# Three elementwise passes of each recurrence head computed by GpSimd instead of VectorE

**Profile.** The page is one execution under the profiler, slowest core; times in us unless marked ns, Lnnn a source line. Parts: engine busy times, 40 slices in busy tenths (PEclk is TensorE's granted clock), DMA queues, the critical chain, the costliest instruction groups (busy, mean ns, idle before and its releaser), DMA issues.

```text
span 1190.9 us, 24466 instructions
## 1 busy us (share of the span) xinstructions
PE 1165.3 (98%) x9910; PEld 1126.4 (95%) x9910; DVE 815.0 (68%) x1497; ACT 509.7 (43%) x852; POOL 179.8 (15%) x152
## 2 busy tenths in 40 slices
PE   9999999999999999999999999999999999999997
PEld 8998889999888999999999999999999999999996
DVE  6995777668886566899537863686458744786547
ACT  5411212346855456765314541454125521554336
POOL 5210000100000345100210021001200020001265
PEclk9999999999999999999999999999999999999998
DMA  8441233536344412211462128221731265122603
GB/s 300 113 129 51 84 86 122 180 91 195 119 128 169 172 37 88 92 37 47 127 239 91 38 65 293 91 56 55 249 126 55 56 201 179 50 57 60 207 21 124
DMA packets 84816, 139.33 MB, mean 117 GB/s; under 512 B 26360, under 2 KB 52504, under 8 KB 84696
## 3 DMA queue, kind: packets, MB, share of 16 engines
q1 hardware_dynamic: 84704, 137.77, 35.7%
HBM read 97.89 MB, written 40.03 MB: 116 GB/s over the span
## 4 chain that ended last, share of the span: by engine, by line
PE 81%; DVE 10%; ACT 3%; issue 2%; DMA 1%; SPq 1%; POOL 0%; POOLq 0%; ACTq 0%; DVEq 0%
PE psum L1995 31%; PE psum L1967 15%; PE psum L1678 12%; PE psum L1697 6%; PE psum L2078 6%; PE psum L1755 3%; PE psum L1667 2%; DVE R L2614 1%; PE psum L1808 1%; PE psum L1790 1%; DVE QK L2413 1%; PE psum L1874 1%; PE psum L1803 1%; DMA raw<-in_w_up 1%; PE psum L1875 1%
## 5 line engine op out<-in xcount | busy, mean ns | idle before, releaser
L1995 PE MATMUL psum<-XH,wh 128*128 128x258 f32 x640 | 181.4, 283 | 2.7 <-DVE TR L2619 1.5
L1995 PE MATMUL psum<-XH,wl 128*128 128x258 f32 x640 | 181.0, 283 | 0.0
L1995 PE MATMUL psum<-TR,wh 128*128 128x258 f32 x640 | 180.9, 283 | 0.0
L1995 PE MATMUL psum<-XL,wh 128*128 128x258 f32 x640 | 179.8, 282 | 0.0
L1608 POOL TENSOR_TENSOR wl<-raw,wh 128x512 fp32r<-128x512 f32 (+2 forms) x36 | 57.7, 1608 | 567.4 <-ACT wh L1279 556.7
L1995 PEld LDWEIGHTS psum<-XH,wh 128*128 128x128 f32 x640 | 121.0, 189 | 3.4 <-issue 3.4
L1967 PE MATMUL psum<-AH,wl 128*128 128x344 f32 x384 | 123.1, 320 | 0.0
L1967 PE MATMUL psum<-AL,wh 128*128 128x344 f32 x384 | 123.1, 320 | 0.0
L1967 PE MATMUL psum<-AH,wh 128*128 128x344 f32 x384 | 122.9, 320 | 0.0
L1995 PEld LDWEIGHTS psum<-XL,wh 128*128 128x128 f32 x640 | 121.5, 190 | 0.0
L1995 PEld LDWEIGHTS psum<-XH,wl 128*128 128x128 f32 x640 | 120.9, 189 | 0.0
(11 more groups left out here) (414 smaller groups left out, 2799.0 us busy)
## 6 DMA issues: line engine op xcount, KB each, us to landing
raw<-in_w_up SPq DMA_DIRECT2D x44, 512.0 KB, 4.0
ub<-rscr SPq DMA_DIRECT2D x16, 516.0 KB, 5.2
rscr<-ub SPq DMA_DIRECT2D x16, 516.0 KB, 3.0
raw<-in_w_dn SPq DMA_DIRECT2D x32, 256.0 KB, 3.2
raw<-in_w_units SPq DMA_DIRECT2D x15, 512.0 KB, 4.5
fscr<-st SPq DMA_DIRECT2D x10, 516.0 KB, 3.0
R<-in_xT SPq DMA_DIRECT2D x8, 516.0 KB, 6.4
RS<-rscr SPq DMA_DIRECT2D x8, 516.0 KB, 4.4
```

The source lines that it names most:

```text
L1995: ins = nc.tensor.matmul(psum[:, bank, 0:QW], a[:, k * P:(k + 1) * P], x, start=(start and p_ == 0), stop=(stop and p_ == 2), skip_group_c ...
```

**Starting point.**

| | before |
|---|---|
| time, median of 3 | 1191.01 us |
| the profiled execution: its time, its span | 1192.59 us, 1190.9 us |
| TensorE matmuls, busy | 1165.3 us (98%) |
| VectorE, busy | 815.0 us (68%) |
| ScalarE, busy | 509.7 us (43%) |
| GpSimd, busy | 179.8 us (15%) |
| mean granted clock of TensorE | 0.995 |
| chain that ended last | TensorE 81%, VectorE 10%, ScalarE 3% |
| VectorE, gate scaling L2390, median of 4 | 0.81 us |
| GpSimd, subtraction of two 128x1024 operands L1531, mean of 9 | 2.43 us |

**Computes.**

```python
f = lb32 + (1.0 - lb32) * jax.nn.sigmoid(fz32)
log_f = jnp.log(jnp.maximum(f, F_FLOOR))
k = (1.0 - lb32) * jax.nn.sigmoid(-fz32)
...
scores = jnp.einsum('bthd,btshd,bshd->btsh', qc, decay, kc)
o = (jnp.einsum('btsh,bshe->bthe', scores, vc)
     + jnp.einsum('bthd,bhde->bthe', qc * jnp.exp(b), S))
```

**Patch.** The two scalings and the floor of each head are issued by GpSimd, in the same order, as soon as the head's sigmoids are done; for head 0 they come behind the clearing of the state tiles. VectorE waits for the floored gates where it took the floor itself, and for the keys where it first reads them.

```diff
+            def clear_states():
+                pool.wait_ge(ys_out, 16 * HEADS)
+                pool.wait_ge(s5_out, 16 * HEADS)
+                me(pool.memset(SC[0][:, :, :], 0.0))
+                me(pool.memset(SC[1][:, :, :], 0.0))
+                me(pool.memset(DG[:, :, :], 0.0))
+                me(pool.memset(S_all[:, 0, :], 0.0), consts)
+
+            def hp_a(h):
+                f = FZ[h % 2]
+                pool.wait_ge(sig_done, h + 1)
+                me(pool.tensor_scalar(K[h % 2][:, :], K[h % 2][:, :], oml[:, h:h + 1], None, ALU.mult), kf_ready)
+                me(pool.tensor_scalar(f[:, :], f[:, :], oml[:, h:h + 1], lb[:, h:h + 1], ALU.mult, ALU.add))
+                me.sync()
+                me(pool.tensor_scalar(f[:, :], f[:, :], F_FLOOR, None, ALU.max), ff_ready)
...
-                elif kind == "hp_a" and c == 0:
-                    ...
+                elif kind == "hp_a":
+                    if c == 0:
+                        clear_states()
+                    hp_a(c)
...
-            def hp_a(h):
-                f = FZ[h % 2]
-                dve.wait_ge(sig_done, h + 1)
-                me(TS(K[h % 2][:, :], K[h % 2][:, :], oml[:, h:h + 1], None, ALU.mult), kf_ready)
-                me(TS(f[:, :], f[:, :], oml[:, h:h + 1], lb[:, h:h + 1], ALU.mult, ALU.add))
-
             def gates(h):
                 f = FZ[h % 2]
                 me.sync()
-                me(TS(f[:, :], f[:, :], F_FLOOR, None, ALU.max))
-                me.sync()
+                dve.wait_ge(ff_ready, h + 1)
                 me(TT(QP[h % 2][:, :], f[:, 0:TP], Q[h % 2][:, 0:TP], ALU.mult))
                 me.sync()
+                dve.wait_ge(kf_ready, h + 1)
                 k0, q1 = (halves(x[h % 2], 1)[i][:, :, 0] for i, x in enumerate((K, QP)))
                 me(STT(neighbours(h), k0, float(P), q1, ALU.mult, ALU.mult), qp_ready)
```

More of the change, by code:

```diff
@@ L581, in layer @@
         sig_done, sg_done, kf_ready, qp_ready, lv_ready = sems("sig_done sg_done kf_ready qp_ready lv_ready")
+        ff_ready, = sems("ff_ready")
         sf_ready, sq_ready, rms_e, o_full, o_out = sems("sf_ready sq_ready rms_e o_full o_out")
@@ L2511, in _ @@
                         dve.wait_ge(*filled(("s5_y", HEADS - 1, 3)))
-                    hp_a(c)
                 elif kind == "level":
```

**Estimate beforehand.** The prediction took TensorE, busy 98% of the span, to bound the kernel. A loss of 1.1 us in head 0 less 0.5 us won in the last head gave +0.6 us: 1191.6 us, range 1189.0 to 1194.4 us.

**Effect.** About level: a run takes 0.37% more time than it did.

The kernel with the change took 1196.51 us (median of 4 runs, 1195.45 to 1197.32), the kernel before beside it 1192.07 us (4 runs, 1190.98 to 1193.30). The ratio is 1.0037, with a 95% interval of 1.0025 to 1.0049: slower, by about 4.4 us.

A forecast was written before the change was run, and what follows sets the result against it.

The forecast's parts named there:

- the size of GpSimd's passes: Key scaling, gate scaling and floor on GpSimd: estimated 1.2 us each, about 3.7 us for the three.
- the slowest case: GpSimd's passes take 2.4 us each, head 0 loses about 4 us, total about 1194.5 us; chance of slower 0.18.
- 1.1 us lost in head 0: Start of head 0: scaling queues behind GpSimd's memsets, keys ready near 215.8 us, TensorE loses about 1.1 us.
- the gates catch up behind the delayed scores: Head 0: gate and floor done at about 218.2 us; after 3.1 us of VectorE the gates catch up with delayed TensorE.
- The queue behind the memsets: Head 0: key scaling waits until GpSimd has cleared four state tiles, the memsets shrinking to end near 214.5 us.
- The win in the last head: Start of the last head: VectorE's chain no longer holds TensorE up, idle there 0.56 us; credited about 0.5 us.
- The other side: A slower kernel: GpSimd's passes of 2.4 us cost head 0 about 4 us through keys and gates; chance of slower 0.18.

The follow-up runs named there:

- the two-operation passes: Against the kernel with the change: key scaling gets an added 0, floor a second maximum, all still on GpSimd; 1194.08 us, ratio 1.0023.

**Why the prediction was wrong.**

**The main cause.** The kernel became about 4.4 us slower, by a factor of 1.0037, because the first recurrence head gets its keys and its floored gates late from GpSimd. The three passes take 7.0 us there (2.92, 1.21 and 2.83), and they begin 1.5 us after the head's sigmoids, when GpSimd has cleared four state tiles. TensorE, which has nothing left to do there, stands idle for 2.56 us until the keys come, and head 0 takes 4.18 us longer in the profiled execution. With head 0's three passes back on VectorE and the other heads left on GpSimd the kernel took 1192.06 us, 1.0005 of the kernel before (0.9996 to 1.0014); with only head 0 on GpSimd it took 1195.68 us, 1.0034 (1.0022 to 1.0047).

Of the 4.9 us between the forecast time of 1191.6 us and the measured 1196.5 us, 1.1 us is the kernel before itself, which took 1191.01 us in the runs at hand and 1192.07 us beside the change. The rest is the change: +0.6 us forecast, +4.4 us measured.

**The step that failed: the size of GpSimd's passes.** The forecast put each pass at 1.2 us and the three at 3.7 us, as an estimate between a 0.96 us memset and a 2.43 us two-input subtraction of the same width. For the gate scaling, a multiply with an add, that was right: 1.21 us. The key scaling, a multiply alone, took 2.92 us, and the floor, a maximum alone, 2.83 us, beyond the end taken for the slowest case. The forecast of 1.1 us lost in head 0 became 4.18 us in the profiled execution, and 3.55 us in the one with only head 0 on GpSimd. When the key scaling was made a multiply with an add of 0 it took 1.12 us, the idle time before the first scores was 0.77 us, near the forecast, and the kernel took 1194.08 us; the floor, made a maximum twice in the same run, took 3.70 us and held up the rest. The page "GPSIMD Engine Reference" of the Trainium skill, section 4.1 "Engine selection", says that one-input work on GpSimd is roughly line-rate. The traces agree for the multiply with an add (1.12 and 1.21 us for 1,032 columns, against 0.81 us on VectorE for the same gate scaling) and disagree for the multiply and the maximum alone.

**The gates came late by the same step.** The forecast let the gates catch up behind the delayed scores. By its own figures they would have: with the floor done at 218.2 us and the 3.4 us that VectorE then took in the traces, an estimate of 221.6 us, against a TensorE that is 1.1 us behind the 221.19 us of the kernel before. With the real passes they didn't. With only head 0 on GpSimd the floor ended at 222.08 us, and TensorE waited 0.80 us more for the gates at its next visit, at full clock. With only head 0's keys moved back to VectorE it waited 1.09 us there (1193.28 us in all), with the floor's second maximum 1.66 us. In these three kernels that visit begins 3.4 us after the floor's end, so the last of the three passes, and not the keys, sets what the head loses. In the kernel with the change the profiled execution shows no such wait, because TensorE ran at the lower clock for some 3.5 us (a granted clock of 0.51) and came later still.

**The queue behind the memsets was seen, and its price hung on the pass.** The memsets run 1.1 us shorter when VectorE's scalings no longer run beside them (the last two take 0.31 and 0.21 us instead of 0.86 and 0.74), where the forecast had some 0.9. With the short key scaling 0.77 us of idle time is left from the queue. With the long one it counts for more: the sigmoid ended at 213.38 us and the key scaling began at 214.88, so without the queue the keys could have come up to 1.5 us sooner (an estimate from these rows; no run put the passes ahead of the memsets).

**The win in the last head was right.** The forecast credited 0.5 us; between head 3's first scores and its sixth-level scores the time fell from 39.33 to 38.81 us, and the 0.56 us wait of TensorE for VectorE's chain is gone. With heads 1 to 3 back on VectorE it is there again (0.54 us, and 39.24 us in all).

**A term was left out: the two engines slow each other.** In heads 1 and 2 the change costs 0.75 us. Beside VectorE the key scaling takes 3.4 to 4.0 us on GpSimd; beside GpSimd a 16-column product takes 0.98 us on VectorE instead of 0.18, and a 1,024-column one 2.06 instead of 1.21. At the end of head 1 TensorE's wait for VectorE grew from 0.69 to 1.44 us, because a 344-column product on VectorE took 1.32 us instead of 0.58. That is also why VectorE's busy time fell by 2.9 us and not by 9.9. The page "GPSIMD Engine Reference" of the Trainium skill, section 1 "Specifications", says that GpSimd shares its SBUF interfaces with VectorE and contends with instructions that read two SBUF inputs. The products named have two such inputs, and their rows agree, though not every such product grew: a 1,024-column one took its 1.21 us beside the key scaling of head 2.

**The other side was named with nearly the right cause.** The forecast's strongest way to a slower kernel was passes of 2.4 us, a loss of some 4 us through keys and gates. That is nearly what happened, at 2.9 us a pass for two of the three and a loss of 3.55 to 4.18 us; that the profiled execution lost a part of it to the lower clock was not foreseen. It was held too unlikely, and the range ended at 1194.4 us, below its own figure of 1194.5.

What stays open is why GpSimd takes a multiply with an add faster than a multiply or a maximum alone. The runs show the durations, not the reason.

**What to carry to other kernels.**

Ask of work moved to another engine what that engine does just before, and how long the first consumer can wait: three of four heads had time to spare, and one head's start made nearly all of the loss. Follow the moved work to its last output too: TensorE met the late gates as soon as the late keys were out of the way. A duration taken from a memset and a subtraction is no bound for a pass of another form; the term that hangs on it needs a range as wide as the forms can differ, above all where the pass comes between the last input and the busiest engine. Work taken off an engine that isn't the bottleneck is worth the wait that it ends there (0.5 us here), not its 9.9 us of busy time.

**What the runs showed of the hardware.**

- On GpSimd, for 128 x 1,032 float32 in place in head 0, with VectorE idle beside it or at most in a copy of 0.45 us, multiply took 2.92 us, maximum 2.83 us, maximum twice 3.70 us, multiply with add 1.12 to 1.21 us. The multiply, the multiply with add and the single maximum took 0.70 to 0.81 us on VectorE with no GpSimd work beside them.
- The same wait need not end in the same clock. After 2.56 us of idle time the granted clock fell to 0.51 in the kernel after; after 2.58 us at the same place it stayed at 1.00 with only head 0 on GpSimd. Between head 3's sixth level and its value products the kernel before, the two-operation passes and the kernel with only head 0's keys on VectorE have 13.32 to 13.34 us, the other three 11.99 to 12.02. Differences of about 1.3 us between two single traces can be this alone.
